# Half of the first adaptive modulation on TensorE, with the head of the kernel reordered around it

## The diff under test

The eight blocks of the first modulation come in the order of `ADA_FIRST` (column block, half of the contraction). The shift blocks (even places) are multiplied by silu(c) on TensorE (`ada_gemv`), 16 products of a 128x128 weight by one column for each block; the scale blocks stay on VectorE. The column sums of layer 0 shrink to the eight scale columns. The loads of x and of the constants are issued after silu(c). The position products use two banks in place of four and are spread between the new products; the transposes come between them, and two groups and the compressed ones come after the columns. The product of a_ba shares the first pass of the first projection block (`first_block`), and its transposes (`few_rows`) follow that block.

```diff
-    for n in range(4):
-        ada(0, n)
+    for n, half in ADA_FIRST:
+        ada(0, n, halves=(half,))
...
+ADA_FIRST = ((0, 0), (2, 0), (0, 1), (2, 1), (1, 0), (3, 0), (1, 1), (3, 1))
...
+        def ada_sums(a):
+
+            return (a + 1) // 2 if a < 8 else a - 3
+
...
-                        sp.wait_ge(S["ada_used"], ada_of[old] + 1)
+                        a = ada_of[old]
+                        if a < 8 and a % 2 == 0:
+                            sp.wait_ge(S["ada_gemv"], a // 2 + 1)
+                        else:
+                            sp.wait_ge(S["ada_used"], ada_sums(a))
...
-            act.dma_start(consts[:, :], I["consts"]).then_inc(S["consts_in"], 16)
-            act.dma_start(xres[:, :, :], I["x"].rearrange("b (m p) d -> p (b m) d", p=P)).then_inc(S["x_in"], 16)
             act.wait_ge(S["params_in"], 16)
             nc.scalar.activation(csil[:, :], param("c"), ACT.Silu).then_inc(S["csil"], 1)
+            act.dma_start(xres[:, :, :], I["x"].rearrange("b (m p) d -> p (b m) d", p=P)).then_inc(S["x_in"], 16)
+            act.dma_start(consts[:, :], I["consts"]).then_inc(S["consts_in"], 16)
...
+            for g in range(2):
+                toep_copy(g)
             act.wait_ge(S["consts_in"], 16)
             norm_stats(0)
...
+            for g in range(2, 6):
+                toep_copy(g)
+            split_hi(0)
+            transposed_hi("h0", shifted=0)
+            split_hi(1)
+            for g in range(6, 8):
+                toep_copy(g)
...
-            split_hi(0)
-            split_hi(1)
-
-            transposed_hi("h0", shifted=0)
...
                 ch.settle()
+                if layer == 0:
+                    ch.link(nc.vector.tensor_tensor(mod_shift[0][:, :], mod_shift[0][:, :], X[0][:, 16:24], ALU.add))
...
-            for _i in range(3):
-                ada_sum()
+            ada_sum()
...
-            for _i in range(3):
-                ada_sum()
+            ada_sum()
             norm_apply("h0")
             for _i in range(2):
                 ada_sum()
+            split_lo(0)
             modulation(0)
-            split_lo(0)
-            shifted_lo("h0", 0)
+            shifted_lo("h0", 0, range(2))
             split_lo(1)
+            shifted_lo("h0", 0, range(2, 4))
 
             dve.wait_ge(S["few_T"], 1)
...
+            def ada_gemv(j):
+
+                n, half = ADA_FIRST[2 * j]
+                b = ada_raw[2 * j]
+                pe.wait_ge(S[f"raw_in{b % RAW_SLOTS}"], loaded(b))
+                w = slot_view(raw[b % RAW_SLOTS], b)
+                for c in range(4):
+                    o = 16 * half + 4 * n + c
+                    for k in range(4):
+                        ins = dt32(X[0][:, o:o + 1], w[:, k, c * P:(c + 1) * P], csil[:, 4 * half + k:4 * half + k + 1],
+                                   start=k == 0, stop=k == 3)
+                ins.then_inc(S["ada_gemv"], 1)
...
+            pe.wait_ge(S["csil"], 1)
+            for j in range(2):
+                ada_gemv(j)
             pe.wait_ge(S["hot_in"], 32)
             pe.wait_ge(S["rbx"], 3)
...
+            for g in range(2):
+                toep_group(g)
+            ada_gemv(2)
+            for g in range(2, 6):
+                toep_group(g)
+            pe.wait_ge(S["consts_in"], 16)
+            transposes("h0")
+            ada_gemv(3)
+            ada_columns(0, 4, first=8)
+            for g in range(6, 8):
+                toep_group(g)
...
+            def first_block():
+
+                _, few_hi, few_lo = take()
+                _, hi, lo = take()
+                pe.wait_ge(S["mod"], 1)
+                for c in range(2):
+                    cs = slice(c * P, (c + 1) * P)
+                    for k in range(KC):
+                        if c == 0:
+                            fresh("h0", k)
+                            ins = few_product(few_hi, few_lo, "h0", 2 * AH, k)
+                            if k == KC - 1:
+                                ins.then_inc(S["w_used"], 1)
+                        ins = passes(X[0][:, c * T:(c + 1) * T], (hi[:, k, cs], lo[:, k, cs]), hT(k), k == 0, k == KC - 1)
+                ins.then_inc(S["w_used"], 1)
+                few_rows("h0", 2 * AH)
+
+            pe.wait_ge(S["toep_out"], 9)
+            first_block()
...
-            for f in range(12):
+            for f in range(1, 12):
...
-                if f == 0:
+                if f == 1:
 
                     pe.wait_ge(S["g_ready"], 1)
```

More of the change, by code:

```diff
@@ L576, in _ @@
             pool.dma_start(rbx[3 * BUCKETS:HOT_ROWS, :], I["neg_row"]).then_inc(S["hot_in"], 16)
-            pool.wait_ge(S["ada_used"], 6)
-            pool.dma_start(sb_mask[:, :], I["sb_mask"]).then_inc(S["mask_in"], 16)
+            pool.wait_ge(S["ada_used"], 3)
+            pool.dma_start(sb_mask[:, :], I["sb_mask"]).then_inc(S["rows_in"], 16)
             for i in range(2):
@@ L596, in ada_add @@
                 if a % 2 == 1:
-                    pool.wait_ge(S["ada_used"], a)
+                    pool.wait_ge(S["ada_used"], ada_sums(a - 1))
                     ch.link(nc.gpsimd.tensor_tensor(acc, acc, w[:, 0, :], ALU.add))
@@ L801, in few_copy, with toep_copy @@
                 nc.scalar.activation(few[0:n, :], G[0][0:n, 0:T], ACT.Copy).then_inc(S["few"], 1)
-            act.dma_start(consts[:, :], I["consts"]).then_inc(S["consts_in"], 16)
-            act.dma_start(xres[:, :, :], I["x"].rearrange("b (m p) d -> p (b m) d", p=P)).then_inc(S["x_in"], 16)
             act.wait_ge(S["params_in"], 16)
             nc.scalar.activation(csil[:, :], param("c"), ACT.Silu).then_inc(S["csil"], 1)
+            act.dma_start(xres[:, :, :], I["x"].rearrange("b (m p) d -> p (b m) d", p=P)).then_inc(S["x_in"], 16)
+            act.dma_start(consts[:, :], I["consts"]).then_inc(S["consts_in"], 16)
+            def toep_copy(g):
+                act.wait_ge(S["toep_done"], g + 1)
+                nc.scalar.activation(toep[:, :, g * 32:(g + 1) * 32],
+                                     G[g % 2][:, :].rearrange("p (j h) -> p h j", h=BH), ACT.Copy).then_inc(S["toep_out"], 1)
+            for g in range(2):
+                toep_copy(g)
             act.wait_ge(S["consts_in"], 16)
             norm_stats(0)
[L810 to L813, removed]
+            for g in range(2, 6):
[5 more added lines that the diff above has]
+                toep_copy(g)
             act.wait_ge(S["toep_done"], 9)
             nc.scalar.activation(bias_cmp[:, :, :, :].rearrange("p q h n -> p q n h"),
-                                 TB[0][:, 0:MT * NCMP * BH].rearrange("p (q n h) -> p q n h", q=MT, h=BH),
+                                 X[1][:, 0:MT * NCMP * BH].rearrange("p (q n h) -> p q n h", q=MT, h=BH),
                                  ACT.Copy).then_inc(S["toep_out"], 1)
-            split_hi(0)
-            split_hi(1)
-            transposed_hi("h0", shifted=0)
             few_copy("a_ba", 2 * AH)
@@ L1318, in _ @@
             ch = Chain(dve, S["dve_own"])
-            a_next = [0]
+            a_next = [1]
             def split_lo(m):
@@ L1339, in ada_sum @@
                 a = a_next[0]
-                a_next[0] += 1
+                a_next[0] += 2 if a < 7 else 1
                 b = ada_raw[a]
@@ L1343, in ada_sum @@
                 w = slot_view(raw[b % RAW_SLOTS], b)
-                col = (a // 2) % 6 * 512
-                acc = ada_acc[:, col:col + 512]
+                n, k0 = ADA_FIRST[a] if a < 8 else ((a // 2) % 6, a % 2)
+                acc = ada_acc[:, n * 512:(n + 1) * 512]
                 if a == 20:
@@ L1348, in ada_sum @@
                 for c in range(4):
-                    k = 4 * (a % 2) + c
+                    k = 4 * k0 + c
                     if k == 0:
@@ L1353, in ada_sum @@
                         if c == 0:
-                            dve.wait_ge(S["ada_used"], a)
+                            dve.wait_ge(S["ada_used"], ada_sums(a) - 1)
                         ins = nc.vector.scalar_tensor_tensor(acc, w[:, c, :], csil[:, k:k + 1], acc, ALU.mult, ALU.add)
@@ L1391, in transposed_lo, with shifted_lo @@
                     ins.then_inc(S["hT_lo"], 1)
-            def shifted_lo(call, layer):
-                for g in range(4):
+            def shifted_lo(call, layer, groups=range(4)):
+                for g in groups:
                     whole = tpair[g % 2][:, :, :]
@@ L1510, in gate_row_0 @@
                 dve.wait_ge(S["gate_rows"], i + 1)
-                dve.wait_ge(S["rows_in"], 64)
+                dve.wait_ge(S["rows_in"], 80)
                 cs = slice(i * 512, (i + 1) * 512)
@@ L2250, in transposes, with toep_group, ada_columns @@
                             ins.then_inc(S["tr_done"], 1)
+            def toep_group(g):
+                if g >= 2:
+                    pe.wait_ge(S["toep_out"], g - 1)
+                for j in range(32):
+                    u = (T - 1) + P - (32 * g + j)
```

(42 more changed lines are left out.)

## What the kernel has to compute

```python
def ada_modulation(c, w, b):
    mod = jax.nn.silu(c) @ w + b                  # c (1, 1024), w (1024, 3072)
    shift, scale, gate = jnp.split(mod, 3, axis=-1)
    return shift[:, None], scale[:, None], gate[:, None]

def first_block(x, c, ...):
    for l in range(DEPTH):                        # DEPTH = 2
        shift, scale, gate = ada_modulation(c, ada_w[l], ada_b[l])
        h = rmsnorm(x, norm_g[l]) * (1.0 + scale) + shift      # x (1, 256, 1024)
        if l < N_A_LAYERS:
            out = gated_deltanet_layer(h, a_in_w[l], ...)      # proj = h @ in_w first
        else:
            out = nsa_layer(h, shared, rel_bias, ...)          # uses rel_bias[t5_bucket(dist)]
        x = x + gate * out
        ...
```

## Where the time went without the edit

| | |
|---|---|
| time, median of 3 runs | 1123.85 us (1123.2 to 1124.07) |
| time of the profiled execution | 1124.4 us |
| its span in the profile | 1122.6 us |
| TensorE matmul busy | 1055.5 us (94%) |
| VectorE busy | 707.6 us (63%) |
| ScalarE busy | 582.1 us (52%) |
| GpSimd busy | 116.7 us (10%) |
| HBM read | 176.27 MB |

### One profiled run, no edit

The page is one execution under the profiler, slowest core; times in us unless marked ns, Lnnn a source line. Parts: engine busy times, 40 slices in busy tenths (PEclk is TensorE's granted clock), DMA queues, the critical chain, the costliest instruction groups (busy, mean ns, idle before and its releaser), DMA issues. The chain is left out here.

```text
span 1122.6 us, 17149 instructions
## 1 busy us (share of the span) xinstructions
PE 1055.5 (94%) x7154; PEld 945.9 (84%) x7154; DVE 707.6 (63%) x1027; ACT 582.1 (52%) x869; POOL 116.7 (10%) x111
## 2 busy tenths in 40 slices
PE   2699988899999999999999999999999989999997
PEld 2599978888899788877988889988988969988996
DVE  5679775586685467577655656455446786555554
ACT  3355545643465455545567655444446886444443
POOL 1100016562040001122000010000000200000000
PEclk9999999999899999999999999999999999999999
DMA  9766433532368733223633336555553435555550
GB/s 325 231 187 187 149 115 112 188 114 82 84 187 255 260 122 113 75 76 113 205 133 113 112 123 216 188 187 184 189 183 121 150 126 185 193 186 188 181 181 37
DMA packets 120428, 178.42 MB, mean 159 GB/s; under 512 B 5188, under 2 KB 80098, under 8 KB 120352
## 3 DMA queue, kind: packets, MB, share of 16 engines
q1 hardware_dynamic: 118816, 172.40, 47.3%
q0 software_dynamic: 1120, 2.97, 0.9%
q10 hardware_dynamic: 416, 1.97, 0.5%
HBM read 176.27 MB, written 1.05 MB: 158 GB/s over the span
## 5 line engine op out<-in xcount | busy, mean ns | idle before, releaser
L1334 DVE TENSOR_TENSOR sb_w_lo<-sb_raw,sb_w_hi 128x2048 fp32r<-128x2048 f32 (+2 forms) x141 | 319.6, 2267 | 217.9 <-ACT sb_w_hi L705 217.6
L705 ACT ACTIVATE sb_w_hi<-sb_raw 128x2048 fp32r<-128x2048 f32 (+2 forms) x141 | 265.9, 1889 | 141.6 <-PE G L2135 112.2
L2133 PE MATMUL X<-sb_hT_hi,sb_w_hi 128*128 128x256 f32 x960 | 273.2, 285 | 4.0 <-DVE sb_hT_lo L1664 2.1
L2134 PE MATMUL X<-sb_hT_lo,sb_w_hi 128*128 128x256 f32 x960 | 271.1, 282 | 0.0
L2135 PE MATMUL X<-sb_hT_hi,sb_w_lo 128*128 128x256 f32 x960 | 271.0, 282 | 0.0
L2133 PEld LDWEIGHTS X<-sb_hT_hi,sb_w_hi 128*128 128x128 f32 x960 | 183.1, 191 | 6.5 <-issue 3.0
L2134 PEld LDWEIGHTS X<-sb_hT_lo,sb_w_hi 128*128 128x128 f32 x960 | 183.2, 191 | 0.6
L2135 PEld LDWEIGHTS X<-sb_hT_hi,sb_w_lo 128*128 128x128 f32 x960 | 183.2, 191 | 0.0
L2133 PE MATMUL G<-sb_w_hi,sb_uT_hi 128*128 128x512 f32 x304 | 121.5, 400 | 4.8 <-DVE sb_uT_lo L2073 4.8
L2135 PE MATMUL G<-sb_w_hi,sb_uT_lo 128*128 128x512 f32 x304 | 120.8, 397 | 0.0
L2134 PE MATMUL G<-sb_w_lo,sb_uT_hi 128*128 128x512 f32 x304 | 120.5, 397 | 0.0
(11 more groups left out here) (442 smaller groups left out, 1793.7 us busy)
## 6 DMA issues: line engine op xcount, KB each, us to landing
sb_raw<-in_mlp_w SPq DMA_DIRECT2D x64, 1024.0 KB, 5.3
sb_raw<-in_ada_w SPq DMA_DIRECT2D x24, 1024.0 KB, 5.1
sb_raw<-in_a_in_w SPq DMA_DIRECT2D x16, 1024.0 KB, 5.7
sb_raw<-in_b_in_w SPq DMA_DIRECT2D x16, 1024.0 KB, 5.5
sb_raw<-in_sb_w_qkv SPq DMA_DIRECT2D x12, 1024.0 KB, 5.2
sb_raw<-in_rg_w_in SPq DMA_DIRECT2D x8, 1024.0 KB, 5.4
sb_raw<-in_a_out_w SPq DMA_DIRECT2D x4, 1024.0 KB, 5.0
sb_raw<-in_b_out_w SPq DMA_DIRECT2D x4, 1024.0 KB, 5.0
```

Of the source, the lines that this page charges most:

```text
L705: nc.scalar.activation(w_hi[s][:, 0:nk * w], raw[b % RAW_SLOTS][:, 0:nk * w], ACT.Copy).then_inc(S["w_hi"], 1)
L1334: nc.vector.tensor_tensor(w_lo[s][:, 0:nk * w], raw[b % RAW_SLOTS][:, 0:nk * w], w_hi[s][:, 0:nk * w].bitcast(F32), ALU.subtract).then_inc ...
L2133: dt32(out, lh, rh, start=first, stop=False, skip_group_check=shared)
L2134: dt32(out, lh, rl, start=False, stop=False, skip_group_check=shared)
```

## Forecast, written ahead of the run

The modulation was taken to bound the head, with TensorE becoming its limit: +4.4 us there and about 3.2 us idle behind the first projection block, +7.6 us in sum. Forecast 1131 us, range 1125 to 1135.

## Timing with the edit

The edit cost 0.77% of the run time.

The changed kernel takes 1131.58 us (median of 6 runs, 1130.93 to 1136.97) against 1123.96 us for the kernel before (6 runs): the ratio is 1.0077, with a 95% interval of 1.0061 to 1.0093. It is slower, by less than 1%.

A forecast was written before the change was run, and what follows sets the result against it.

The forecast's parts named there:

- The main cause: Head, up to the modulation: one-column products, 6.83 us per block, make TensorE the limit; modulation at 46.8 against 42.4 us, +4.4 us.
- The second cause: Behind the first projection block: VectorE waits for a_ba's small transposes before splitting the next weights; TensorE idles about 3.2 us.
- The first block: From the modulation to the end of the first projection block: about 18.5 us, kept as before.
- the sum: Head: start 6.3, four blocks 27.3, position products 5.3, transposes 3.5, columns 3.4, giving 45.8 us; the whole effect +7.6 us.
- the step on the clock: Head: nothing wide runs ahead, so every block of one-column products runs at 1.2 GHz, 6.83 us each.
- The strongest counter-case: Head: one-column products at 2.4 GHz, 3.9 us each; modulation near 36 us, time about 1121 us; faster given 0.13.

## Review

### Why the prediction was right, and where it fell short

The changed kernel takes 1131.58 us against 1123.96 (ratio 1.0077, 1.0061 to 1.0093); forecast were 1131 us and two causes, and both are the ones that the runs show.

**The main cause: the one-column products made TensorE the limit of the modulation.** Forecast was that four groups of 32 instructions (16 products, 128x128 by one column) would cost 6.83 us each at the lower clock, as the column sums had, and hold up the modulation by 4.4 us. The trace of the changed kernel shows 6.96, 6.99, 6.96 and 6.83 us, and TensorE without a break from 17.4 to 52.5 us; VectorE finished its last sum at 41.5 us and then waited 8.3 us for TensorE. With all eight sums back on VectorE and everything else left as changed, the kernel took 1126.85 us, 1.0022 of the time before (1.0008 to 1.0035): of the loss of 0.77%, 0.55 points go with the products. With the products kept, but all position products and the product of a_ba back in their old places, it took 1131.81 us, 1.0070 of the time before. The diff saves VectorE time that TensorE pays for at more than twice the price, since two blocks cost VectorE 6.0 us in the kernel before (32.1 to 38.2 us).

**The second cause: a wait that was left where it stood.** Forecast was about 3.2 us of idle TensorE ahead of the second projection block, because the small transposes of a_ba moved behind the first block while VectorE still waits for them before it splits the next weights. The trace shows 2.76 us, 3.05 with the transposes themselves. With only that split moved ahead of the wait, the idle time was 1.13 us and the kernel took 1129.46 us in place of 1131.58 (ratios to the kernel before 1.0058 and 1.0077, with overlapping intervals). The times alone would not settle it; the traces do: with the sums back the third block began 3.8 us later than before, and with the sums back and the split moved it began at 67.3 us, as before, and the kernel took 1123.93 us, 1.0003 of the time before (0.9993 to 1.0013). So these two account for the loss; what is left of the change, the order of the loads, the spread position products and the shared product, is worth nothing measurable in sum.

**The first block.** From the modulation to the end of the first block 18.5 us were kept as before. The trace of the changed kernel shows 18.2 us (50.63 to 68.85).

**What the sum left out.** In the profiled execution, which took 1136.97 us, the modulation came 8.3 us later and not 4.4. The sum let TensorE run from the first block on without a wait; the trace has a wait of 3.5 us for the third weight block. When x and the constants were loaded later, that wait went, but the third group still began at 25.90 us (26.00 before that), behind a wait of 2.39 us for another block, and the kernel gained nothing (1135.17 us). The sum also left out that after the idle time the second block ran its first passes at the lower clock (0.55 granted) and took 7.35 us, where the same passes took 5.83 us in the kernel before.

**Where the step on the clock was too firm.** The forecast took all four groups at 1.2 GHz. In three traces of kernels that have the products, each with one other edit, the last group took 3.90 to 4.02 us, at the higher clock; in two of them (x loaded later, the split moved) TensorE's order up to there is the changed kernel's own, and the modulation came at 47.4 us. Two traces of the changed kernel, of 1136.97 and 1136.18 us, have it at 6.83 us. A last group at 2.4 GHz is worth 2.9 us. It does not by itself set the runs near 1131 us apart from those near 1136: with x loaded later the last group took 4.02 us, and that execution took 1135.79 us. A stretch far behind the change also differs between executions. It runs from the normalized output of layer a to the modulated x of the second layer; the three lines are the changed kernel, the kernel before, and the changed kernel with the split moved (start and end, length, PE, PEld, DVE, ACT and POOL busy, then PEclk, DMA share, GB/s):

```profile
288.50:328.60 40.10, 37.92 (x226) 34.15 (x225) 26.50 (x38) 19.54 (x35) 7.18 (x11) 0.87 0.35 91
...
276.20:316.20 40.00, 37.81 (x227) 34.13 (x226) 26.45 (x38) 19.53 (x35) 7.18 (x11) 0.87 0.35 91
...
283.10:320.10 37.00, 34.80 (x225) 31.13 (x224) 26.48 (x38) 19.53 (x35) 7.20 (x11) 0.95 0.37 100
```

The same work takes 40.1, 40.0 and 37.0 us, the last at a granted clock of 0.95 in place of 0.87. Which of these two differences the runs near 1131 us had is not shown, since none of them was traced. So the median landed on the forecast with some luck: the sum left out the wait for the load (3.5 us) and the slow passes of the second block (1.5 us), and it priced the last group 2.9 us too high wherever that ran at the higher clock.

The Trainium skill says in TensorE: Matmul & The Clock Gate, "What's actually happening", that the default state is throttled and that activity releases the throttle. The traces agree for wide passes: in the first block of the changed kernel 256-column passes begin 0.213 us apart up to 61.7 us (1.2 GHz), and 0.12 us apart from 62.1 us on (2.4 GHz). For the one-column products they set a limit to it: TensorE worked without a break from 17.4 to 52.5 us in the changed kernel, and all the products there stayed at 1.2 GHz.

**The strongest counter-case.** Products at 2.4 GHz throughout, a modulation near 36 us (35.1 by the forecast's own terms) and about 1121 us did not come about in any run. The nearest was one group of four, and even then the modulation came at 47.4 us at the earliest, 5 us later than before the change.

### What to carry to other kernels

In these traces an instruction with one column took TensorE as long as a pass over 256 columns at the same clock (0.213 us), and the first three groups of products ran at the lower clock in every trace that has them. So price such a product by a row of the same form in the same stretch, and compare with what the other engine waits for, not with what it is busy with. When a result is moved later in one engine's order, look for the instruction of another engine that waits for it, and for what stands behind that wait. A wait for a load can move to the next load when the transfers are the limit, so judge an edit there by when the last group starts.

### What the runs showed of the hardware

- The same 32 one-column instructions took 6.83 us in one execution and 3.90 us in another, at the same place of nearly the same program (39.6 us): the clock in the head is not the same from run to run.
- In four traces an idle time of 2.76 us ahead of the second block was followed, within that block, by passes at half the clock, at a cost of 1.5 us; in two traces with 1.13 us of idle time it was not.
- The same stretch of the kernel, which the change does not touch, took 40.0 us at a granted clock of 0.87 in one execution and 37.0 us at 0.95 in another. The end time of a single trace therefore says little of an effect of 2 us; the start of a block right behind the change says more.
- The granted clock of the profile's stretches reads 1.00 in the head (26 to 52 us), where one-column instructions start 0.213 us apart, and 0.55 at 72 to 75.5 us, where 256-column passes do. In the head the level has to be read from the distance of the instructions.
